# A sine and a tree of decay products change their places in two in-order instruction streams

### Which function is being tuned?

```python
def conv_ffn(x, w_up, conv_w, conv_b, w_down):
    hdn = x @ w_up
    hdn = lax.conv_general_dilated(hdn, conv_w[:, None, :], ...) + conv_b   # causal, width 3
    gate, up = jnp.split(hdn, 2, axis=-1)
    return (jax.nn.gelu(gate, approximate=True) * up) @ w_down

def partial_rope(x, positions):
    ang = positions.astype(jnp.float32)[..., None] * inv_freq
    cos = jnp.cos(ang)[:, :, None, :]
    sin = jnp.sin(ang)[:, :, None, :]
    ...

def hgrn2_mixer(h, lower_bound, w_in, gnorm_w, w_out):
    q, f, i, z = jnp.split(h @ w_in, ...)
    q = jax.nn.silu(q)
    log_f = jnp.logaddexp(jnp.log(lb), jnp.log1p(-lb) + jax.nn.log_sigmoid(f))
    k = -jnp.expm1(log_f)
    o = chunked_gated_recurrence(q, k, i, log_f)     # decays are products of exp(log_f)
    o = o * lax.rsqrt(jnp.mean(o * o, axis=-1, keepdims=True) + NORM_EPS) * gnorm_w
    return (o.reshape(B, T, REC_WIDTH) * jax.nn.silu(z)) @ w_out
```

### Which lines change?

The sine moves from the end of chunk 1 of the first MLP to the point ahead of its first chunk, in front of the table load for GELU that stands there; the second table load for GELU goes away. On VectorE `block_totals` moves from between the two evacuations of the recurrence's queries to just ahead of `pick_diagonal`, and its wait for the gates is dropped.

```diff
                 if layer == 0:
                     act.wait_ge(conv_loaded, 16)
+                    act.wait_ge(rope["arg"], 1)
+                    nc.scalar.activation(cosin[:, :, :, :], ang[:, 2:4, :, :], ACT.Sin).then_inc(rope["sin"], 1)
                 act.preload_act_table_set("gelu_apprx_tanh_and_others")
...
                 for j in range(3):
                     chunk(j)
-                    if layer == 0 and j == 1:
-                        act.wait_ge(rope["arg"], 1)
-                        nc.scalar.activation(cosin[:, :, :, :], ang[:, 2:4, :, :], ACT.Sin).then_inc(rope["sin"], 1)
-                        act.preload_act_table_set("gelu_apprx_tanh_and_others")
...
             def block_totals():
 
-                dve.wait_ge(rec["ready"], 2)
                 for n in range(1, 7):
...
             evac_features("rec_q", 0, qT)
-            block_totals()
             split_to(ri + 1)
             first_queries(0)
             evac_features("rec_q", 1, qT)
             split_to(ri + 2)
             first_queries(1)
             split_to(ri + 3)
+            block_totals()
             pick_diagonal()
             decay(1)
             pick(1)
```

### What does the profiler show before the change?

One profiled execution on the slowest core, in us unless ns is written; L12 is line 12 of the kernel. 1 busy time (PEld: TensorE's weight loads), 2 busy tenths in 40 slices (PEclk: granted clock), 3 DMA queues, 4 the chain that ended last, 5 costly groups with the idle time before them and its releaser, 6 DMA issues.

```text
span 887.3 us, 15059 instructions
## 1 busy us (share of the span) xinstructions
PE 875.4 (99%) x5840; PEld 759.3 (86%) x5840; DVE 678.9 (77%) x948; ACT 513.5 (58%) x752; POOL 49.4 (6%) x86
## 2 busy tenths in 40 slices
PE   8999999999999999999999999999999999999997
PEld 8999879888888889888798888888888878998886
DVE  5756659887887987565589887888878877699684
ACT  6565547765565674565476655656735756542452
POOL 3900000000000010000010000000000001000000
PEclk9999999999999999999999999999999999999999
DMA  8553424646536445433455445545253243452321
GB/s 292 190 179 143 138 99 167 228 154 229 194 142 219 160 148 209 143 102 136 143 202 198 181 180 204 185 167 212 95 214 136 103 143 134 175 206 88 137 95 48
DMA packets 21977, 144.64 MB, mean 163 GB/s; under 512 B 2831, under 2 KB 3103, under 8 KB 5280
## 3 DMA queue, kind: packets, MB, share of 16 engines
q1 hardware_dynamic: 20448, 139.47, 43.7%
q0 software_dynamic: 1328, 4.32, 1.6%
q10 hardware_dynamic: 144, 0.04, 0.0%
HBM read 142.78 MB, written 1.05 MB: 162 GB/s over the span
## 4 chain that ended last, share of the span: by engine, by line
PE 94%; DVE 2%; issue 1%; ACT 1%; DMA 1%; POOL 0%; POOLq 0%; DVEq 0%; SPq 0%
PE psC L1900 17%; PE psC L1813 12%; PE psC L1814 11%; PE psC L1815 11%; PE psC L1902 9%; PE psD L1813 5%; PE psD L1815 5%; PE psD L1814 5%; PE psC L1929 2%; PE psC L1931 2%; PE psC L1938 2%; PE psD L2184 2%; PE psD L2161 1%; PE psD L2559 1%; PE psD L2173 1%
## 5 line engine op out<-in xcount | busy, mean ns | idle before, releaser
L1024 DVE TENSOR_TENSOR w_lo<-raw,w_hi 128x2048 fp32r<-128x2048 f32 x125 | 285.8, 2288 | 59.5 <-ACT w_hi L511 59.0
L511 ACT ACTIVATE w_hi<-raw 128x2048 fp32r<-128x2048 f32 x125 | 238.6, 1913 | 72.7 <-PE psC L1815 40.6
L1900 PE MATMUL psC<-xT,w_hi 128*128 128x512 f32 x640 | 226.7, 398 | 0.0
L1902 PE MATMUL psC<-xT,w_lo 128*128 128x256 f32 x640 | 179.7, 281 | 0.0
L1900 PEld LDWEIGHTS psC<-xT,w_hi 128*128 128x128 f32 x640 | 120.3, 188 | 29.7
L1902 PEld LDWEIGHTS psC<-xT,w_lo 128*128 128x128 f32 x640 | 120.9, 189 | 0.6
L1813 PE MATMUL psC<-xT,w_hi 128*128 128x256 f32 x320 | 92.2, 288 | 0.0
L1814 PE MATMUL psC<-xT,w_hi 128*128 128x256 f32 x320 | 90.5, 283 | 0.0
L1815 PE MATMUL psC<-xT,w_lo 128*128 128x256 f32 x320 | 90.4, 283 | 0.0
L1813 PE MATMUL psD<-w_hi,oT_hi 128*128 128x512 f32 x208 | 81.8, 393 | 0.3
L1815 PE MATMUL psD<-w_hi,oT_lo 128*128 128x512 f32 x208 | 81.2, 390 | 0.0
(11 more groups left out here) (320 smaller groups left out, 1529.1 us busy)
## 6 DMA issues: line engine op xcount, KB each, us to landing
raw<-stream SPq DMA_DIRECT2D x130, 1024.0 KB, 4.8
gbc<-post_g POOLq DMA_DIRECT2D x6, 512.0 KB, 4.7
h<-x_in SPq DMA_DIRECT2D x2, 512.0 KB, 4.4
raw<-stream SPq DMA_DIRECT2D x4, 256.0 KB, 6.4
out<-h SPq DMA_DIRECT2D x3, 256.0 KB, 2.0
arena<-b_in POOLq DMA_DIRECT2D x1, 640.0 KB, 5.9
out<-h SPq DMA_DIRECT2D x2, 128.0 KB, 2.0
pv<-pvec POOLq DMA_DIRECT2D x1, 176.0 KB, 6.4
```

The source lines that it names most:

```text
L511: nc.scalar.activation(w_hi[:, slot, :], raw[:, raw_slot, :], ACT.Copy).then_inc(hi_done, 1)
L1024: V.tensor_tensor(w_lo[:, slot, :], raw[:, raw_slot, :], w_hi[:, slot, :].bitcast(F32), ALU.subtract).then_inc(lo_done, 1)
L1900: MM(psC[:, up_bank(e, a), :], hi[:, k, a * P:a * P + P], xT[:, kk_, :, :].rearrange("p i t -> p (i t)"), start=(kk_ == 0), stop=False, sk ...
L1902: ins = MM(psC[:, up_bank(e, a), 0:T], lo[:, k, a * P:a * P + P], xT[:, kk_, 0, :], start=False, stop=(kk_ == KT - 1), skip_group_check=True)
```

### What were the times without the change?

| what | value |
|---|---|
| median of three runs | 888.3 us |
| the profiled execution's own time, and its span | 889.07 us, 887.3 us |
| busy: TensorE / weight loads / VectorE / ScalarE | 875.4 / 759.3 / 678.9 / 513.5 us |
| chain that ended last | 94% TensorE, 2% VectorE |
| granted TensorE clock, mean | 0.998 |
| ScalarE at 140.16 us: table load for GELU (line 618) | 1.28 us |
| ScalarE at 166.51 us: table load for the sine, sine, table load for GELU (lines 671, 672) | 1.28, 0.23, 1.28 us |

### Did it help?

The kernel now needs 0.57% more time.

The changed kernel takes 893.25 us (median of four runs, 892.9 to 894.29) against 888.16 us before: a ratio of 1.0057, interval 1.0040 to 1.0076. That is slower by 5.1 us, where 3.0 us were predicted; the time lies above the predicted range (889.9 to 892.3). The profiled execution took 894.28 us, its span is 892.6 us.

What follows compares the result with a forecast made beforehand. The prediction took TensorE to bound the kernel, busy for 875.4 of 887.3 us. It summed 888.3 + 2.6 (recurrence) + 0.4 (sine) = 891.3 us, range 889.9 to 892.3.

Steps and rivals of the forecast that it cites:

- The totals gain nothing where they stood: Recurrence, VectorE: removing the six block totals (3.2 us) from their old place frees nothing, as VectorE would otherwise wait there.
- Decay(1) comes 2.9 us later, and TensorE, with a slack of 0.44 us, stands for about 2.5 us ahead of level 2: Recurrence: late block totals delay this scaling on VectorE by 3.2 less 0.30 us, so TensorE waits about 2.5 us.
- Later levels don't give it back, so the loss of this part is 2.6 us: Recurrence: VectorE and TensorE alternate in the later levels, so the delay stays and comes to some 2.6 us.
- All that follows on TensorE shifts with it: TensorE behind the recurrence's levels: everything that follows comes later by the recurrence's loss of some 2.6 us.
- The sine ahead of chunk 0 of the first MLP costs some 0.4 us: First MLP: sine and table load, 1.5 us, delay VectorE's scaling and TensorE's third block of chunk 1; some 0.4 us.
- The table load saved after chunk 1 gives nothing: First MLP, ScalarE: the saved load lies on an engine for which TensorE doesn't wait, so it gains nothing.
- The strongest way to no change, decay(1) late only by its slack: Recurrence and MLP: delay only 0.44 us, sine's delay absorbed, time stays 888.4 us; chance of same 0.07, faster 0.03.

### Why was the prediction wrong?

**The main cause of the loss: TensorE stands ahead of level 2, a group of 64 narrow matmuls of the recurrence, because the block totals now run on VectorE just ahead of decay(1), the scaling that this level needs; and behind that wait TensorE's clock falls to half.** With the totals moved alone the kernel took 892.97 us, against 888.5 for the kernel before in the same round of runs; the trace of the changed kernel shows a wait of 2.50 us and then about 6.8 us at a granted clock of 0.50.

- *The totals gain nothing where they stood.* Right: VectorE then waited 2.93 us for ScalarE at that place, where it had worked on the totals.
- *Decay(1) comes 2.9 us later, and TensorE, with a slack of 0.44 us, stands for about 2.5 us ahead of level 2.* Right: 2.50 us in the changed kernel, 2.49 us with the totals moved alone.
- *Later levels don't give it back, so the loss of this part is 2.6 us.* The first half is right: VectorE and TensorE hand the work to each other there, and level 5 waits 0.30 us for its decay as it did before. As the share of the wait, 2.6 us holds: with the wait filled by 20 matmuls on a constant, the clock stayed at 1.00 and level 3 started 808.95 - 796.40 = 12.55 us after level 1 instead of 806.64 - 796.83 = 9.81, so 2.7 us later.
- *All that follows on TensorE shifts with it.* This is the step that failed. It took TensorE to run on at its old speed after standing, and so put the clock at nothing. Instead level 2 took 2.91 instead of 2.06 us and the wide products behind it 0.63 instead of 0.39 us; from level 2 to level 3 the changed kernel lost another 3.1 us in the profiled execution. The kernel with the wait filled, with the same late chain on VectorE, lost 0.2 us there. Over the timed runs this term is smaller, and the slow stretch wasn't equally long in the two traces with the wait of 2.5 us: the changed kernel lost 5.1 us (893.25 against 888.16) and the one with the wait filled 0.0037 x 888.5 = 3.3 us, which leaves 1.8 us for the clock; by the two medians themselves (893.25 and 891.88) it is 1.4 us. This is an estimate, since the intervals of the two ratios overlap.
- *The sine ahead of chunk 0 of the first MLP costs some 0.4 us.* The mechanism held: TensorE waited 0.33 us for VectorE's scaling of chunk 0 in the changed kernel and 0.36 us with the sine moved alone. By time the sine alone cost 0.6 us, 889.09 against 888.5, with an interval that holds zero.
- *The table load saved after chunk 1 gives nothing.* Nothing speaks against it: ScalarE's busy time fell by 1.1 us, and the kernel with the sine moved alone is not faster.
- *The strongest way to no change, decay(1) late only by its slack*, did not come about: the wait was 2.50 us.

So the sum was 2.6 + 0.4 = 3.0 us. Wait and sine together measured 3.3 us, and the 1.4 to 1.8 us of the clock, which the sum did not have, made the range too low.

The Trainium skill, "TensorE: Matmul & The Clock Gate", section "Part 1: The HAM clock gate", says that a gate passes the array's clock at 1.2 or 2.4 GHz according to how busy TensorE has lately been. The rows here agree: the granted clock is 0.50, the lower level, behind the wait, 1.00 from about 812 us on, and 1.00 throughout when the wait is filled.

### What carries over to other kernels?

Where TensorE sets the time, a new wait is not priced by its own length alone: read the granted clock in the stretches behind it, since the matmuls that follow may pay again, here an estimated 1.4 to 1.8 us on top of a wait of 2.5 us. Work that isn't needed yet belongs where its engine waits anyway; the totals cost nothing where VectorE otherwise waited 2.93 us for ScalarE, and cost TensorE a wait when put between two levels that hand work to each other. Where a wait can't be avoided, matmuls that would end before it does can keep the clock up, as 20 of them did here.

### What was not expected of the hardware?

The clock did not fall during the wait but behind it, when TensorE was at work again: in the changed kernel the wait ended at 803.84 us and the stretch from 803 to 805 still shows 0.93. With a shorter wait of 1.26 us (one of the six products back at its old place), which ended at 802.93 us, the stretch from 804 to 805 us is at 1.00 and the next at 0.55. Behind that shorter wait the clock fell only in some executions: seven of ten have a mean granted clock of 0.999 or more, too high for the 3.4 us at half clock that the profiled one shows. How long the clock stays down differs as well: about 6.8 us in the profiled execution of the changed kernel and 3.4 us in that with the totals moved alone, behind waits of 2.50 and 2.49 us. What decides between these outcomes is not shown. Nor is it shown whether the narrow matmuls of level 2 have a part in the fall: without a wait ahead of them the clock stayed at 1.00, and no run has wide matmuls behind the wait.
